# One mixer pass over all tokens, or two, with the expert gathers of the first half beside the second

## What was changed

The mixer is run twice, p = 0 for prompt tokens 0 to 255 and the samples (288 columns), p = 1 for tokens 256 to 511 (256 columns). Every slab is then used for one product, and w_in, w_glu, w_pool, w_proj_a, w_proj_b, w_out and peer_wq are loaded twice. The state of the scan and 15 pooling rows (`tail`) are kept from pass 0 to pass 1. Selection is done per pass, three tiles and then two. In pass 0 a product of pass 1's w_in stands in each head; in pass 1 two of the dense products do. The gather steps begin in pass 0's selection and are placed among VectorE's work of pass 1: all dot products first, then all additions. Until the one-hots are done the gathers have three row buffers, then five. The loops of TensorE, ScalarE, VectorE and the queue of slabs, which were loops of the program, are unrolled.

```diff
-FIRST = 256
-OWN = (0, 1, 4)
-REST = (2, 3)
-BUFS = 5
-U_END = (128, 384 - LEAD, 547)
+TP = T // 2
+NP = (TP + NS, TP)
+TILES = (3, 2)
+LEAD = 24
+U_END = (128, 256, 288)
+WEIGH = (128 + LEAD, 256 + LEAD, 288 + LEAD)
+AFTER_HEADS = 16
+AFTER_S5 = AFTER_HEADS + 8
+AFTER_POOL = AFTER_S5 + 6
+AFTER_PB = AFTER_POOL + 16
+AFTER_ZA = AFTER_PB + 56
+AFTER_OUT = AFTER_ZA + 38
+AFTER_LATE = AFTER_OUT + 16
+AFTER_HOTS = AFTER_LATE + 16
+def after_dense(m):
+    return min(STEPS_END, AFTER_HOTS + math.ceil((m - 2 * PER + 1) * (STEPS_END - AFTER_HOTS) / 216))
+def buffer_of(n):
+    return n % 3 if n < AFTER_HOTS else (3, 4, AFTER_HOTS % 3, (AFTER_HOTS + 1) % 3, (AFTER_HOTS + 2) % 3)[
+        (n - AFTER_HOTS) % 5]
...
 # SyncE: the slabs
+            def slab(src, products, user="product_done"):
+                n = len(free_at)
+                if n >= 4:
+                    name, value = free_at[n - 4]
+                    sp.wait_ge(s[name], value)
+                dst = V(RING + SLAB * (n % 4), SLAB)
+                sp.dma_start(dst, src).then_inc(ring_full[n % 4], 16)
+                free_at.append((user, used[user].step(products)))
...
 # TensorE
-            def product(weights, src, blocks, halves=(0, 1)):
-                for h in halves:
-                    pe.wait_ge(s["acc_free"], acc.step())
+            def product(weights, src, blocks):
+                n = src.shape[2]
+                out = ACC[acc.n % 2][:, 0:n]
+                pe.wait_ge(s["acc_free"], acc.step())
+                for k, (w, b) in enumerate(zip(weights, blocks)):
+                    last = mm(out, w, src[:, b, :], start=k == 0, stop=k == len(blocks) - 1)
+                last.then_inc(s["product_done"], 1)
...
+            s5(0)
+            mixer(0)
...
+            for hd in range(HEADS):
+                main16(mT[0])
+                main16(mT[0])
+                scores(hd, 0, 0, acc.n - 1)
+                main16(hT[1])
+                scores(hd, 1, 0, acc.n - 1)
+            s5(1)
+            mixer(1)
...
+            for hd in range(HEADS):
+                main16(mT[1])
+                main16(mT[1])
+                scores(hd, 0, 1, acc.n - 1)
+                dense(2 * hd)
+                dense(2 * hd + 1)
+                scores(hd, 1, 1, acc.n)
+            for m in range(PER + 2, 2 * PER):
+                dense(m)
+                for q in range(6 * (m - PER - 2), min(6 * (m - PER - 1), TP // 4)):
+                    one_hots(q)
...
 # VectorE, pass 1 and after
+            chunks(1)                  # steps(AFTER_HEADS + 2 * c + b // 2 + 1) after units 1 and 3
+            prompt_pool(1)
+            dve.wait_ge(s["prompt_out"], 16 * 3)
+            signal("pooled")
+            steps(AFTER_POOL)
+            mixer(1)                   # steps(AFTER_POOL + m + 1), steps(AFTER_PB + 7 * (i + 1))
+            steps(AFTER_ZA + 8)
+            keys_columns()
+            steps(AFTER_OUT)
+            add_rows(1)
+            squares(x1[1], (1,), V(E + D, D))
+            normalise(x1[1], xn[1])
+            modulate(mT[1], 1, SC2, SH2)
+            for hd in range(HEADS):
+                head(hd, 1)
+                steps(AFTER_OUT + 2 * hd + 2)
```

More of the change, by code:

```diff
@@ L301, in laps @@
[L301 to L320, removed]
@@ L359, in gate_chunk, with up_rows @@
+            def up_rows(m):
+                slab(i_["peer_ut"][U_OF[m]], 1, "dense_done")
+            for hd in range(HEADS):
+                for m in range(2):
+                    whole(w_q, 2 * hd + m)
+                for m in range(2):
+                    up_rows(2 * hd + m)
             def gate_chunk(c):
@@ L557, in _ @@
             mm(ADA[:, 0:128], ada_rows, ada_rows, start=True, stop=True)
-            with loop(pe, 2, (lap, 1), (ada_, 4)):
-                for j in range(4):
-                    ada(j)
-                lap.step()
+            for m in range(8):
+                ada()
             pe.wait_ge(s["rows_laid"], 1)
@@ L568, in _ @@
             turn([((X, Z)[k][:, 128 * u:128 * u + 128], h0_rows[k][:, u, :]) for k in range(2) for u in range(2)])
-            with loop(pe, 3, (lap, 1), (ada_, 4)):
-                for j in range(4):
-                    ada(j)
-                lap.step()
+            for m in range(12):
+                ada()
             pe.wait_ge(s["c_weights_in"], 16 * 16)
@@ new lines, in keys_turn, with gt2_turn @@
+            def keys_turn():
+                j = arrived()
+                for half in range(2):
+                    X, Z = pair()
+                    turn([((X, Z)[k // 4][:, 128 * (k % 4):128 * (k % 4) + 128], slab16[j][:, 8 * half + k, :])
+                          for k in range(8)])
+            def gt2_turn(rows):
+                pe.wait_ge(s["expand_ready"], 3)
+                off = WIDE_GT2 + (0 if rows == 128 else 2048)
+                for q in range(2):
+                    X, Z = pair()
+                    turn([((X, Z)[k // 4][0:rows, 128 * (k % 4):128 * (k % 4) + 128],
+                           V(off + rows * (8 * q + k), rows)) for k in range(8)])
@@ new lines, in mixer @@
+            def mixer(p):
+                pe.wait_ge(s["z_ready"], p + 1)
+                for m in range(4):
+                    main8(uaT[p])
+                pe.wait_ge(s["wpool_in"], 16 * p + 16)
+                pe.wait_ge(s["pooled"], p + 1)
+                for g in range(4):
+                    for m in range(2):
+                        product([wpool[p][:, 2 * g + k, 128 * m:128 * m + 128] for k in range(2)], ubT[p],
+                                (2 * g, 2 * g + 1))
+                pe.wait_ge(s["yb_ready"], p + 1)
+                for m in range(8):
+                    main8(ybT[p])
+                    if p == 0:
+                        ada()
+                pe.wait_ge(s["ya_ready"], p + 1)
+                for m in range(8):
+                    main16(hT[p])
+                    if p == 0:
+                        ada()
+                    main16(hT[p])
+                    main8(yaT[p])
+                pe.wait_ge(s["merged_ready"], p + 1)
+                for m in range(KD):
+                    main16(mT[p])
+                    if p == 0:
+                        ada()
+                    if m == KEYS_TURN[p]:
+                        keys_turn()
+                    if p == 1 and m in GT2_TURNS:
+                        gt2_turn(128 if m == GT2_TURNS[0] else NS)
@@ new lines, in scores @@
+            def scores(hd, j, p, reads):
+                X, Z = pair()
+                pe.wait_ge(s["pair_free"], pairs.step())
+                pe.wait_ge(s["acc_free"], reads + 2)
+                for t in range(TILES[p]):
+                    last = mm(X[:, 128 * t:128 * t + 128], qT[j][:, 128 * t:128 * t + 128],
+                              V(KT + 128 * (2 * hd + j), 128), start=True, stop=True)
+                last.then_inc(s["pair_full"], 1)
+            pe.wait_ge(s["xn_ready"], 1)
@@ L780, in _ @@
-            units.n, gated_in = 2 * PER, Count()
+            for k in range(KD):
+                columns_to_rows(outT[0], k, V3(WIDE1, KD, 128))
+            pe.wait_ge(s["col_ready"], 3)
+            for m in range(3):
+                main16(hT[1])
+            pe.wait_ge(s["xn_ready"], 3)
+            for k in range(KD):
+                rows_to_columns(xn[0], k)
+                if k % 4 == 3:
+                    main16(hT[1])
+            main16(hT[1])
+            pe.wait_ge(s["expand_ready"], 2)
@@ new lines, in _ @@
+            pe.wait_ge(s["ub_ready"], 2)
+            X, Z = pair()
+            turn([((X, Z)[a // 4][0:BUF, 128 * (a % 4):128 * (a % 4) + 128], ubT[1][:, a, TP - BUF:TP])
+                  for a in range(NA)])
+            mixer(1)
+            pe.wait_ge(s["out_ready"], 2)
+            for k in range(KD):
+                columns_to_rows(outT[1], k)
+            pe.wait_ge(s["xn_ready"], 4)
+            for k in range(KD):
+                rows_to_columns(xn[1], k)
+            pe.wait_ge(s["col_ready"], 4)
@@ new lines, in _, with free_bank, dense @@
+            pe.wait_ge(s["keys_laid"], 2)
+            def free_bank(m):
+                older = bank_before(m)
+                if older is None:
+                    return
+                if older in U_OF:
+                    pe.wait_ge(s["h_read"], U_OF[older] + 1)
+                else:
+                    pe.wait_ge(s["sum_read"], V_OF[older][0] * KD + V_OF[older][1] + 1)
+            def dense(m):
+                j = arrived()
+                free_bank(m)
+                if m in U_OF:
+                    rows = mT[1]
+                else:
+                    rows = hid[V_OF[m][0] % 2]
+                for k in range(KD):
+                    last = mm(dense_out(m), slab16[j][:, k, :], rows[:, k, :], start=k == 0, stop=k == KD - 1)
+                last.then_inc(s["dense_done"], 1)
@@ L786, in _, with one_hots @@
             pe.wait_ge(s["pair_free"], pairs.n + 2)
-            for q in range(FIRST // 4):
```

(249 more changed lines are left out.)

1301 lines of the change are left out of this document (568 added, 733 removed).

## The program it belongs to

```python
def _layer(x, c, h0, buf, start_pos, lw):
    mod = silu(c) @ w_ada + b_ada                      # six shifts, scales and gates of 2048
    h = _rmsnorm(x, g1) * (1.0 + sc1) + sh1
    z = h @ w_in                                       # 2048 x 6144
    u_a, u_b, z_ga, z_gb = jnp.split(z, ...)
    y_a, s_re, s_im = _s5_branch(u_a, h0, ...)         # scan, gelu, w_glu (1024 x 1024)
    y_b, new_buf = _pool_branch(u_b, buf, ...)         # windows 2, 4, 8, 16, w_pool
    merged = sigmoid(z_ga) * (y_a @ p_a) + sigmoid(z_gb) * (y_b @ p_b)
    x = x + gt1 * (merged @ w_o)
    h2 = _rmsnorm(x, g2) * (1.0 + sc2) + sh2
    x = x + gt2 * _peer(h2, w_q, keys, u_tab, v_tab)   # w_q 2048 x 2048, 16384 experts

def _peer(x, w_q, keys, u_tab, v_tab):                 # 8 heads, 128 x 128 keys
    q = (x @ w_q).reshape(-1, PEER_HEADS, 2, PEER_HALF)
    s = jnp.einsum('nhkd,hkmd->nhkm', q, keys)
    top_s, top_i = lax.top_k(s, 16)
    # top 16 of the 256 sums of a head: 128 experts a token, gates by softmax
    act = gelu(jnp.einsum('nd,nkd->nk', xc, u_tab[ec]))
    return jnp.einsum('nk,nkd->nd', gc * act, v_tab[ec])
```

## Where the time went without the edit

| what | before |
|---|---|
| time, median of 3 runs | 4508.06 us (4505.58 to 4508.07) |
| the profiled execution's own time | 4511.46 us |
| its span | 4509.7 us |
| TensorE (PE) busy | 3923.7 us, 87% |
| VectorE (DVE) busy | 2476.7 us, 55% |
| ScalarE (ACT), GpSimd (POOL) busy | 295.9 us, 783.7 us |
| DMA moved | 1150.19 MB, mean 255 GB/s |

### Profiler output for the unedited kernel

One profiled execution on the slowest core, in us unless ns is written; L12 is line 12 of the kernel. 1 busy time (PEld: TensorE's weight loads), 2 busy tenths in 40 slices (PEclk: granted clock), 3 DMA queues, 4 the chain that ended last, 5 costly groups with the idle time before them and its releaser, 6 DMA issues.

```text
span 4509.7 us, 52847 instructions
## 1 busy us (share of the span) xinstructions
PE 3923.7 (87%) x21371; PEld 3334.1 (74%) x21371; DVE 2476.7 (55%) x4078; ACT 295.9 (7%) x733; POOL 783.7 (17%) x633
## 2 busy tenths in 40 slices
PE   4899999999999998873569756999989889989897
PEld 3688888888888887662458645888878778878786
DVE  1501877661000001698886497666666666676766
ACT  1000000011000001000000110000000000000000
POOL 1000000000000000034241023232232323232321
PEclk8899998889999999986789877999999999999999
DMA  9644222223433544267578577999999999999997
GB/s 269 169 131 130 75 74 56 75 69 109 110 84 102 149 130 115 75 242 295 225 310 358 179 246 280 422 421 421 421 416 421 418 420 397 421 415 421 419 404 306
DMA packets 547038, 1150.19 MB, mean 255 GB/s; under 512 B 18361, under 2 KB 433553, under 8 KB 434488
## 3 DMA queue, kind: packets, MB, share of 16 engines
q0 software_dynamic: 86016, 617.22, 33.6%
q1 hardware_dynamic: 426377, 503.13, 33.4%
q10 hardware_dynamic: 34496, 27.79, 1.9%
HBM read 1119.79 MB, written 28.64 MB: 255 GB/s over the span
## 4 chain that ended last, share of the span: by engine, by line
PE 46%; DMA 34%; DVE 13%; issue 4%; POOL 2%; SPq 1%; ACT 0%; DVEq 0%; ACTq 0%
PE banks L515 30%; DMA arena<-peer_v,arena 17%; DMA arena<-peer_u,arena 14%; PE banks L760 5%; PE banks L628 3%; DVE arena L1540 3%; POOL arena L441 2%; DVE arena L1531 2%; PE banks L542 2%; DMA arena<-w_ada 2%; PE banks L771 2%; PE banks L792 1%; PE banks L501 1%; SPq L311 1%; DVE arena L1742 1%
## 5 line engine op out<-in xcount | busy, mean ns | idle before, releaser
L515 PE MATMUL banks<-arena 128*128 128x272 f32 x6464 | 1545.1, 401 | 6.0 <-DVEq L1090 5.1
L515 PEld LDWEIGHTS banks<-arena 128*128 128x128 f32 x6464 | 1247.0, 194 | 278.3 <-issue 15.8
L771 PE MATMUL banks<-arena 128*128 128x256 f32 x4096 | 913.3, 386 | 121.8 <-DVE arena L1765 92.8
L771 PEld LDWEIGHTS banks<-arena 128*128 128x128 f32 x4096 | 790.4, 194 | 242.9 <-DVE arena L1765 75.7
L760 PE MATMUL banks<-arena 128*128 128x256 f32 x4096 | 893.0, 381 | 25.4 <-ACT arena L1007 14.7
L760 PEld LDWEIGHTS banks<-arena 128*128 128x128 f32 x4096 | 782.4, 191 | 135.4 <-ACT arena L1007 15.1
L1540 DVE SCALAR_TENSOR_TENSOR arena<-arena 128x2048 f32<-128x2048 f32 x285 | 670.1, 2351 | 340.7 <-DMA arena<-peer_v,arena 339.1
L1531 DVE SCALAR_TENSOR_TENSOR arena<-arena 128x2048 f32<-128x2048 f32 x288 | 656.0, 2291 | 262.2 <-DMA arena<-peer_u,arena 257.6
L441 POOL DMA_INDIRECT arena<-peer_u,arena x288 | 423.0, 1469 | 1107.0 <-DVE arena L1531 662.6
L441 POOL DMA_INDIRECT arena<-peer_v,arena x288 | 329.6, 1144 | 773.3 <-DVE arena L1540 436.7
L744 PE MATMUL banks<-arena 128*128 x160 | 27.6, 332 | 198.1 <-DVEq L1710 190.0
(11 more groups left out here) (259 smaller groups left out, 2153.4 us busy)
## 6 DMA issues: line engine op xcount, KB each, us to landing
arena<-peer_ut SPq DMA_DIRECT2D x128, 1024.0 KB, 9.5
arena<-peer_vd SPq DMA_DIRECT2D x128, 1024.0 KB, 9.2
arena<-w_ada SPq DMA_DIRECT2D x96, 1024.0 KB, 8.8
arena<-w_in SPq DMA_DIRECT2D x48, 1024.0 KB, 6.0
arena<-w_out SPq DMA_DIRECT2D x16, 1024.0 KB, 6.1
arena<-peer_wq SPq DMA_DIRECT2D x16, 1024.0 KB, 5.9
gates<-arena ACTq DMA_DIRECT2D x16, 1024.0 KB, 5.1
arena<-gates SPq DMA_DIRECT2D x16, 1024.0 KB, 10.0
```

The costliest lines, as they stand in the source:

```text
L515: last = mm(ACC[h][:, 0:HALF], w, src[:, k, HALF * h:HALF * h + HALF], start=n == 0, stop=n == len(blocks) - 1)
L771: last = mm(DENSE[j % 4], w[:, k, :], hidden[:, k, :], start=k == 0, stop=k == PER - 1)
```

## Expected

TensorE was taken to carry the kernel, busy 3923.7 of 4509.7 us, with DMA bounding the last stage. Sum: 4508 - 220 (selection idle) - 70 (early steps) + 50 (added costs) = 4268 us; predicted 4265, range 4170 to 4410.

## On the chip

The kernel now needs 3.2% less time.

The two-pass kernel takes 4362.28 us (median of four runs, 4355.06 to 4367.56) against 4507.68 us. The ratio is 0.9677 (95% interval 0.9661 to 0.9694): 145 us less, inside the range, but only 60% of the gain of 243 us that was forecast.

What follows compares the result with a forecast made beforehand.

Steps and rivals of the forecast that it cites:

- 28 more early steps: Last stage, bound by DMA: 172 gather steps done before it against 144, 29 MB, so 70 us less.
- The token columns stay: Mixer products: 288 and then 256 columns replace twice 272, so TensorE's time for the products stays.
- About 220 of 314 idle us in the selection go: Selection, 1920 to 2820 us: TensorE waits for VectorE's top-16 and one-hots; about 220 of 314 idle us go.
- selection for five tiles as 27 us a head and for three as 17: VectorE's selection time a head, estimated: about 27 us for five tiles, 17 for three, 12 for two.
- The step that failed: From 1920 to 2040 us: two heads of five tiles passed, 52.0 of 120 us being dot products; hence 27 us a head.
- Against that 50 us: Added cost 50 us: 48 transpose turns and second mixer-selection boundary; 105 MB of weights reload under TensorE work, DMA at 95 GB/s.
- The strongest way to slower: Second mixer: some 120 VectorE steps of 2.3 us delay TensorE, unrolled loops fetch more; near 4560 us, slower 0.07.

## Afterwards

### Why the forecast had the direction right and the size wrong

The main cause of the 145 us: expert gathers got a cheaper place in front of the last stage. The 124 steps beside the second scan and mixer are worth 184 us there. The forecast had counted this place only as 28 more early steps (70 us) and expected most of the gain from products beside the selection. The last stage has 224 dense products on TensorE, while DMA brings their slabs and all gathered rows that are still missing; it is bound by DMA in all these kernels (403 to 408 GB/s, and up to 421 in the page's slices). Its length follows from how many gather steps (1 MB and one VectorE instruction each) were done before it, and what differs is what doing them early costs:

| kernel | time, us | steps before the last stage | it begins at, us | its length, us |
|---|---|---|---|---|
| one pass, 2 steps a head | 4579 | 46 | 2580 | 1997 |
| one pass, 16 steps a head (the kernel before) | 4508 | 144 | 2771 | 1739 |
| two passes, no step beside the second mixer | 4546 | 48 | 2550 | 1996 |
| two passes (the kernel after) | 4362 | 172 | 2672 | 1681 |
| the same, 94 of these steps without their data | 4254 | 172 | 2574 | 1678 |

The two columns on the right are from one profiled execution of each kernel; those before and after take 4509.7 and 4352.8 us, 157 us apart, where the medians are 145 us apart.

A step done early takes 2.5 to 2.6 us off the last stage (257/98 and 316/124). In the one-pass kernel an early step stood among the heads' selection, in front of the scores that TensorE needed, and made everything before the last stage 1.9 us longer (191/98). Beside the second scan and mixer it costs 1.0 us (123/124), and most of that is its transfer: with the data of 94 of the 124 left out and VectorE's instructions kept, 99 of the 123 us went. In one pass this place doesn't exist, since the experts of a token are known only behind its whole mixer. So the 124 steps beside the mixer are worth 184 us (4546 to 4362), where the 98 in the heads were worth 71 (4579 to 4508). The split in itself, the filling products with it and about as many steps early in both, gives 33 us (4579 to 4546). 184 + 33 - 71 = 146 us. The parts are differences along one order of changes; in another order they may divide otherwise.

Point by point:

- *The token columns stay, so TensorE's work stays.* Right: its busy time went from 3923.7 to 3940.6 us, and the transposes and boundaries of a second pass are in that.
- *About 220 of 314 idle us in the selection go.* About the right size: before the last stage TensorE was idle for 438 us and is for 311, 81 of them the new ones beside the second mixer, so 207 us of the old ones went. But there are two errors in it. I took selection for five tiles as 27 us a head and for three as 17. The trace of the kernel before has one wait of the scores for VectorE every 76 us; 16 dot products are 37 of these and 6 us are waits for their rows, so five tiles take about 34 us a head. (With 2 steps a head, a head took VectorE 38.3 us, less 4.5 for its two dot products the same 34.) For three tiles, kernel after, one head's first selection instruction and the next one's, with its two dot products before it, are:

```profile
1313.30 0.69 DVE L1729 MAX8 arena<-banks 128x8 f32<-128x128 f32 x3
...
1336.65 2.29 DVE L1209 SCALAR_TENSOR_TENSOR arena<-arena 128x2048 f32<-128x2048 f32 x1
...
1338.87 2.29 DVE L1209 SCALAR_TENSOR_TENSOR arena<-arena 128x2048 f32<-128x2048 f32 x1
...
1341.09 0.69 DVE L1729 MAX8 arena<-banks 128x8 f32<-128x128 f32 x3
```

  That is 27.8 us a head, 23.2 of them for the selection. It is more than TensorE's 23.6 us a head; VectorE falls behind and TensorE waits 39 us at the start of the second scan (16.3 for the selection, 22.6 for the scan's first state). The step that failed was to count heads by the four reductions in one window: the first of the two had begun 6 us ahead of it. And I read the idle time as made by top-16 work that needs products beside it. It was made mostly by the 16 gather steps a head: with 2 a head in one pass, the others moved to the last stage, TensorE was busy for 347 of 363 us and waited 10.3 us for the selection instead of 190.0. Taking the filling products out of both selections of the two-pass kernel cost only 43 us.
- *28 more early steps take 70 us off the last stage.* Right: 59 us, from 1739 to 1681.
- *Against that 50 us: the second loads are harmless at 95 GB/s, and a second boundary.* This is the term that was mis-sized most. Up to the last stage the forecast was 170 us less (220 - 50); the traces show 98 (2771 to 2672). 95 GB/s was the rate of a mixer without gathers. With its slabs and seven gathers in each turn of the gated products the second mixer asks for more than DMA delivers: TensorE is idle for 81 of 390 us there, and with the data of 94 gathers left out, VectorE doing the same instructions, the kernel took 4254 us, 108 us less. The reload as such was free: without any step there TensorE was busy for 364 of 368 us, with every weight loaded a second time.
- *The strongest way to slower, VectorE's steps in front of the gating with three buffers.* It holds for 12.7 us of wait that stayed when the data was left out; the rest was DMA. Larger fetching of unrolled instructions shows nowhere: 2.77 MB for 1.65 on the instruction queue, and "issue" is 3% of the chain for 4%.

What stays open: of the 33 us for the split alone I can't say how they divide, since smaller selections, the filling products and the second boundary all changed. How many of the 94 steps would be better kept for the last stage wasn't tried. Nor was it tried how far more early steps would pay: TensorE is busy for 1580 of the last stage's 1681 us, so at 2.5 us a step some 40 more, an estimate, would bring it to TensorE's own length.

### What to carry to other kernels

When one stage is bound by DMA, price each candidate place for an early transfer twice: what it takes off that stage, and what it adds where it stands, by what waits behind it on the engine that consumes it. TensorE's idle time in a stage can be made by work that was put there for another reason; take that work away once before providing a filler for the idle time. Before a load is put beside a stage with its own weights, add up both demands over the length of one turn: an average of 95 GB/s says only that there is room, not how much.

### What was not expected of the hardware

A slab of mixer weights costs the DMA engines more than its bytes. DMA queues (packets, MB, share of 16 engines): of the kernel after from 1740 to 2120 us, and from 2672 to 4353 us.

```profile
q0 software_dynamic: 12833, 93.38, 62.0%
q1 hardware_dynamic: 72494, 43.73, 40.8%
...
q0 software_dynamic: 58848, 428.37, 61.6%
q1 hardware_dynamic: 33571, 244.36, 35.2%
```

In the last stage queue 1 brings rows of 8 KB: 0.352 x 1681 us / 244.36 MB = 2.42 us of all 16 engines for a MB, as the gathers do (0.616 x 1681 / 428.37 = 2.42). In the mixer it brings column blocks in pieces of 512 bytes and 1 KB: 0.408 x 380 / 43.73 = 3.55 us a MB. The gathers beside them stay at 2.52. Nor do the gathers make the slabs dear: with no step beside the mixer queue 1 costs the same, 0.571 x 260 / 41.85 = 3.55 us a MB, from 1740 to 2000 us of that kernel:

```profile
q1 hardware_dynamic: 69800, 41.85, 57.1%
```

Short pieces and a stride between them come together in these loads; which of the two costs the time isn't separated. Slabs at 3.55 us a MB are why the engines were busy at 362 GB/s there and could give 421 in the last stage. A turn of the gated products (seven gathers, two w_in slabs, one of w_proj_a) asks, by these rows, for an estimated 7 x 1.05 x 2.52 + 3 x 1.05 x 3.55 = 29.7 us of DMA, against 21.3 us of TensorE (two products of 7.1 us and two of half that). In the 240 us from 1740 to 1980 us the trace has 56 gather instructions, as many as eight turns have: 30 us a turn. Slabs of w_out that land in 5.9 us without gathers beside them took 24.6 us. These are the rows of w_out (size, median us to landing), without and with the gathers:

```profile
arena<-w_out SPq DMA_DIRECT2D x16, 1024.0 KB, 5.9
```

```profile
arena<-w_out SPq DMA_DIRECT2D x16, 1024.0 KB, 24.6
```

The Trainium skill, page "DMA: Bandwidth & Descriptors", section "Specifications", gives 512 bytes as the smallest transfer for full rate. The trace doesn't agree for these loads: strided pieces, mostly of 512 bytes, ran at 282 GB/s of engine time (1 / 3.55), and 8 KB ones at 413.
